# Router logits from the sum itself in four column groups, with the norm's row factors and gains applied later

### What does this kernel compute?

```python
x = x + merge_mixers(o_a, o_b, o_c, lp)                 # ends with @ w_out
x = x + hier_moe(rms_norm(x, lp['norm_ffn']), lp)       # top-1 of 4 groups, then top-2 of 4 experts in it

def rms_norm(x, g):
    y = x * lax.rsqrt(jnp.mean(x * x, axis=-1, keepdims=True) + EPS)
    return y * g
```

### What was edited?

The norm's three factors (row, gain, and what needs them) are taken apart. TensorE turns `x1` as it is; the gain is multiplied in where VectorE stores a turned job (`m.feat`, one value per feature); the logits are summed from that and multiplied by the row factor `rstd` where the bias is added. The logit product has the router weights (padded to 32 columns by GpSimd) as weights and 320 token columns moving; four feature tiles go to four groups of 32 output partitions, summed by a product with `fold`. The turning jobs go feature by feature instead of row tile by row tile, with the logit products of a feature set between. The squares are summed per chunk (`squares`), three of four within `phase_out`. ScalarE writes `h2` as `x1` times `rstd`, without the gain, and the experts get the gain in `split_x`, per 128 features. VectorE's low parts of the first four expert pieces move from `phase_route` into `phase_moe`; ScalarE's high parts stand around Exp. In `stream_split` the loop over all pairs of chunks but the last is written out where there are two pairs, as in `phase_out`, since `squares` needs its chunk's number as a constant; the diff is cut to what else it does.

```diff
...
-            sp.dma_start(gain[:], dram(io["norm_ffn"], 0, (0, P), (1, D))).then_inc(gain_in, 16)
...
         def _(dve):
...
-            dve.sem_inc(free_v, 2)
+            dve.memset(m.ffn_ssq[:], 1.0).then_inc(free_v, 2)
...
-            dve.wait_ge(gain_in, 16)
-            for t in range(3):
-                r = ROWS[t]
-                dve.wait_ge(rooted, t + 1)
-                v.link(dve.reciprocal(rstd[:r, t:t + 1], rms[:r, t:t + 1]))
-                v.link(dve.tensor_scalar(m.h2[:r, t, :], m.x1[:r, t, :], rstd[:r, t:t + 1], None, ALU.mult))
-                v.mark(dve.tensor_tensor(m.h2[:r, t, :], m.h2[:r, t, :], gain[:r, :], ALU.mult))
...
                 act.copy(second[:], acc[c][2][NTS:, :]).then_inc(free_a, 1)
+                if 2 * i + c:
+                    squares(act, m, 2 * i + c - 1)
...
-            act.wait_ge(free_v, 2 + NCH)
-            for t in range(3):
-                r = ROWS[t]
-                act.activation(m.h2[:r, t, :], m.x1[:r, t, :], ACT.Square, accum_out=ssq[:r, t:t + 1]).then_inc(summed, 1)
-                act.wait_ge(summed, t + 1)
-                act.activation(rms[:r, t:t + 1], ssq[:r, t:t + 1], ACT.Sqrt, bias=m.eps[:r, :], scale=1.0 / D).then_inc(rooted, 1)
+def squares(act, m, ch):
+    x = slice(ch * 512, ch * 512 + 512)
+    for t in range(3):
+        r = ROWS[t]
+        last = act.activation(m.h2[:r, t, x], m.x1[:r, t, x], ACT.Square, accum_out=m.ffn_ssq[:r, t, ch:ch + 1])
+    return last
...
-        h2T, rw, rb = sb("rt_h2T", [P, KT, T]), m.rt_w, m.rt_b
+        h2T, rw, rb = sb("rt_h2T", [P, KT, T]), sb("rt_w", [P, KT, 32]), m.rt_b
+        fold2, fold = sb("rt_fold2", [P, 64]), sb("rt_fold", [P, 32])
+        tot, rms, rstd, part = sb("ffn_sum", [P, 3]), sb("ffn_rms", [P, 3]), sb("ffn_rstd", [P, 3]), sb("rt_part", [P, T])
...
+        kps = ctx.enter_context(nc.psum_tensor("rt_kps", [P, 512], F32))
...
-        jobs = [(t, k0) for t in range(3) for k0 in (0, 4, 8, 12)]
...
+        summed, totalled, rooted, scale_ready, scaled = n_("summed"), n_("totalled"), n_("rooted"), n_("scale_ready"), n_("scaled")
+        w_ready, folded, part_made, part_ready = n_("w_ready"), n_("fold_ready"), n_("part_made"), n_("part_ready")
+        jobs = [(t, k0) for k0 in (0, 4, 8, 12) for t in range(3)]
...
             for t in range(3):
+                sp.wait_ge(scaled, t + 1)
...
         def _(pe):
-            turn_with_gain_pe(pe, m, lambda t, k: m.h2[:ROWS[t], t, k * P:(k + 1) * P], tps, jobs, lambda e, n: None, turned, stored)
-            pe.wait_ge(m.rt_in, 16 * 7)
+            def logits_of(k0):
+                pe.wait_ge(stored, 3 * (k0 // 4) + 3)
+                for j in range(4):
+                    mm = pe.matmul(kps[32 * j:32 * j + 32, :T], rw[:, k0 + j, :], h2T[:, k0 + j, :], start=(k0 == 0), stop=(k0 == KT - 4))
+                return mm
+            for n, (t, k0) in enumerate(jobs):
+                r = ROWS[t]
+                if n >= 2:
+                    pe.wait_ge(stored, n - 1)
+                for j in range(4):
+                    mm = pe.transpose(tps[:, n % 2, j * P:j * P + r], m.x1[:r, t, (k0 + j) * P:(k0 + j + 1) * P], m.const("ident")[:r, :r])
+                mm.then_inc(turned, 1)
+                if n == 5:
+                    pe.wait_ge(w_ready, 1)
+                if n % 3 == 2 and n > 3:
+                    logits_of(k0 - 4)
+            logits_of(KT - 4).then_inc(part_made, 1)
+            pe.wait_ge(folded, 1)
+            pe.wait_ge(part_ready, 1)
...
-                pe.wait_ge(stored, 4 * t + 4)
-                for k in range(KT):
-                    mm = pe.matmul(lps[:r, t, :20], h2T[:, k, t * P:t * P + r], rw[:, k, :], start=(k == 0), stop=(k == KT - 1))
-                mm.then_inc(logits, 1)
+                pe.matmul(lps[:r, t, :20], part[:, t * P:t * P + r], fold[:, :20], start=True, stop=True).then_inc(logits, 1)
...
         def _(act):
-            for n in range(RING):
+            def split(n):
...
+            squares(act, m, 3).then_inc(summed, 1)
+            act.wait_ge(totalled, 1)
+            act.activation(rms[:], tot[:], ACT.Sqrt, bias=m.eps[:], scale=1.0 / D).then_inc(rooted, 1)
+            act.wait_ge(scale_ready, 1)
+            for t in range(3):
+                r = ROWS[t]
+                act.activation(m.h2[:r, t, :], m.x1[:r, t, :], ACT.Copy, scale=rstd[:r, t:t + 1]).then_inc(scaled, 1)
+            split(0)
+            split(1)
...
             act.activation(ex[:], ex[:], ACT.Exp).then_inc(exps, 1)
+            split(2)
+            split(3)
+        @block.gpsimd
+        def _(pool):
+            p = Chain(pool, pool_step)
+            I = m.const("ident")
+            p.link(pool.memset(rw[:], 0.0))
+            pool.wait_ge(m.rt_in, 16 * 7)
+            pool.tensor_copy(rw[:, :, :20], m.rt_w).then_inc(w_ready, 1)
+            p.link(pool.tensor_tensor(fold2[:], I[:, :64], I[:, 64:], ALU.add))
+            pool.tensor_tensor(fold[:], fold2[:, :32], fold2[:, 32:], ALU.add).then_inc(folded, 1)
...
+            g0 = FEAT_AT["norm_ffn"][0]
             for n, (t, k0) in enumerate(jobs):
+                r = ROWS[t]
                 dve.wait_ge(turned, n + 1)
-                dve.tensor_copy(h2T[:, k0:k0 + 4, t * P:t * P + ROWS[t]], view(tps[:, n % 2, :], (P, 4), (1, ROWS[t]))).then_inc(stored, 1)
-            for n in range(RING):
-                dve.wait_ge(m.ex_high, n + 1)
-                split_low(dve, m.low[n][:], m.ring[n][:], m.high[n][:]).then_inc(m.ex_low, 1)
+                tt(h2T[:, k0:k0 + 4, t * P:t * P + r], view(tps[:, n % 2, :], (P, 4), (1, r)), view(m.feat[:, g0 + k0:], (1, 4), (0, r)), ALU.mult).then_inc(stored, 1)
+                if n == 5:
+                    dve.wait_ge(summed, 1)
+                    red(tot[:], m.ffn_ssq[:], AX_X, ALU.add).then_inc(totalled, 1)
+                if n == 7:
+                    dve.wait_ge(rooted, 1)
+                    dve.reciprocal(rstd[:], rms[:]).then_inc(scale_ready, 1)
+            dve.wait_ge(part_made, 1)
+            dve.tensor_copy(part[:], kps[:, :T]).then_inc(part_ready, 1)
+            dve.wait_ge(scale_ready, 1)
+            dve.wait_ge(logits, 3)
...
-                dve.wait_ge(logits, t + 1)
-                v.mark(tt(lg[:r, t, :], lps[:r, t, :4], rb[:r, :4], ALU.add))
-                v.mark(tt(view(le[:r, 4 * t, :], (1, 16)), lps[:r, t, 4:20], rb[:r, 4:], ALU.add))
+                for out, cols in ((lg[:r, t, :], slice(0, 4)), (view(le[:r, 4 * t, :], (1, 16)), slice(4, 20))):
+                    v.mark(dve.scalar_tensor_tensor(out=out, in0=lps[:r, t, cols], scalar=rstd[:r, t:t + 1], in1=rb[:r, cols], op0=ALU.mult, op1=ALU.add))
...
                 act.wait_ge(x_made, w * 4 + (q + 1))
-                split_high(act.copy, view(XTh[:, 4 * q, :], (1, 512)), (A if q < 2 else B)[:, q % 2, :]).then_inc(x_high, 1)
+                for j in range(4):
+                    k = 4 * q + j
+                    last = act.activation(XTh[:, k, :].bitcast(F32R), (A if q < 2 else B)[:, q % 2, j * P:(j + 1) * P], ACT.Copy, scale=m.feat[:, g0 + k:g0 + k + 1])
+                last.then_inc(x_high, 1)
...
                 dve.wait_ge(x_high, w * 4 + (q + 1))
-                split_low(dve, view(XT[:, 4 * q, :], (1, 512)), (A if q < 2 else B)[:, q % 2, :], view(XTh[:, 4 * q, :], (1, 512))).then_inc(x_low, 1)
+                for j in range(4):
+                    k = 4 * q + j
+                    last = dve.scalar_tensor_tensor(out=XT[:, k, :].bitcast(F32R), in0=(A if q < 2 else B)[:, q % 2, j * P:(j + 1) * P],
+                                                    scalar=m.feat[:, g0 + k:g0 + k + 1], in1=XTh[:, k, :], op0=ALU.mult, op1=ALU.subtract)
+                last.then_inc(x_low, 1)
...
+            for n in range(RING):
+                split(0, n)
...
```

22 lines of the change are left out of this document (11 added, 11 removed).

### Where does the old version spend its time?

How to read it: one execution, slowest core, us unless ns; L and a number is a source line. 1 busy time by engine, 2 the same in 40 slices (tenths; PEclk the granted TensorE clock), 3 DMA queues, 4 the chain that set the end, 5 groups by cost and what they waited for, 6 DMA issues and landing times. The chain is left out here.

```text
span 1881.8 us, 28202 instructions
## 1 busy us (share of the span) xinstructions
PE 1566.4 (83%) x9370; PEld 1240.5 (66%) x9370; DVE 1160.4 (62%) x1622; ACT 812.6 (43%) x1000; POOL 253.0 (13%) x347
## 2 busy tenths in 40 slices
PE   3799999989969978886234799659999999999997
PEld 2799997555557755554113577547877887787785
DVE  5243332554434566555996542657888888788788
ACT  4122221343425524443104331325675676676575
POOL 0100003343020035652600000010000000000000
PEclk9899999999966779988567799569999999999999
DMA  5854458999533458995001842148998998898896
GB/s 161 221 148 136 128 151 149 169 163 143 75 79 97 184 113 195 213 205 122 3 4 42 246 164 85 56 161 293 368 361 295 359 362 308 321 376 309 314 371 254
DMA packets 325414, 371.79 MB, mean 198 GB/s; under 512 B 193846, under 2 KB 227923, under 8 KB 314851
## 3 DMA queue, kind: packets, MB, share of 16 engines
q1 hardware_dynamic: 309650, 327.71, 57.7%
q0 software_dynamic: 14544, 43.01, 10.2%
q10 hardware_dynamic: 1152, 0.26, 0.1%
HBM read 362.84 MB, written 19.47 MB: 203 GB/s over the span
## 5 line engine op out<-in xcount | busy, mean ns | idle before, releaser
L154 DVE TENSOR_TENSOR w_low<-w_raw,w_high 128x2048 fp32r<-128x2048 f32 x212 | 484.8, 2290 | 138.5 <-ACT w_high L150 137.5
L150 ACT CAST w_high<-w_raw 128x2048 fp32r<-128x2048 f32 x212 | 404.3, 1911 | 228.9 <-PE ex_A L161 92.1
L159 PE MATMUL ex_A<-w_high,ex_XT_high 128*128 128x512 f32 x512 | 203.6, 398 | 0.0
L161 PE MATMUL ex_A<-w_high,ex_XT 128*128 128x512 f32 x512 | 202.4, 395 | 0.0
L160 PE MATMUL ex_A<-w_low,ex_XT_high 128*128 128x512 f32 x512 | 202.2, 395 | 0.0
L159 PE MATMUL proj_acc<-w_in_high,hT_high 128*128 128x296 f32 x448 | 135.5, 302 | 14.4 <-DVE w_in_low L154 14.4
L446 POOL DMA_DIRECT2D cmp_pages<-in_cache_kv_cmp x128 | 87.2, 686 | 389.0 <-issue 389.0
L160 PE MATMUL proj_acc<-w_in_low,hT_high 128*128 128x296 f32 x448 | 135.5, 302 | 0.0
L161 PE MATMUL proj_acc<-w_in_high,hT_low 128*128 128x296 f32 x448 | 135.2, 302 | 0.0
L569 PE MATMUL cmp_zps<-cmp_xT,cmp_w1s 128*128 128x512 f32 (+1 forms) x288 | 119.2, 569 | 10.3 <-DVE cmp_xT L623 6.7
L154 DVE TENSOR_TENSOR w_in_low<-w_in_slot,w_in_high 128x1184 fp32r<-128x1184 f32 x56 | 76.5, 1389 | 81.4 <-ACT w_in_high L150 81.4
(11 more groups left out here) (520 smaller groups left out, 2836.6 us busy)
## 6 DMA issues: line engine op xcount, KB each, us to landing
w_raw<-in_expert_w SPq DMA_DIRECT2D x196, 1024.0 KB, 5.6
w_in_slot<-in_w_in SPq DMA_DIRECT2D x56, 592.0 KB, 4.8
cmp_pages<-in_cache_kv_cmp POOLq DMA_DIRECT2D x128, 128.0 KB, 8.0
cmp_pages<-in_cache_kv_cmp SPq DMA_DIRECT2D x128, 128.0 KB, 6.9
w_raw<-in_w_out SPq DMA_DIRECT2D x16, 1024.0 KB, 7.5
sel_k_rows<-in_cache_kv_sel POOLq DMA_DIRECT2D x64, 128.0 KB, 3.8
sel_k_rows<-in_cache_kv_sel SPq DMA_DIRECT2D x64, 128.0 KB
sel_v_rows<-in_cache_kv_sel SPq DMA_DIRECT2D x64, 128.0 KB, 3.7
```

Source lines behind the costliest of these rows:

```text
L150: return copy(high.bitcast(F32R), x)
L154: return dve.tensor_tensor(low.bitcast(F32R), x, high, ALU.subtract)
L159: pe.matmul(out, r(a_high), r(b_high), start=start, stop=False)
L161: return pe.matmul(out, r(a_low), r(b_high), start=False, stop=stop)
```

### How long did it take before?

| | |
|---|---|
| median of three runs | 1888.9 us (1888.11 to 1889.89) |
| the profiled execution | 1883.43 us, its span 1881.8 us |
| TensorE busy | 1566.4 us, 83% of the span |
| VectorE busy | 1160.4 us, 62% |
| ScalarE busy | 812.6 us, 43% |
| GpSimd busy | 253.0 us, 13% |
| DMA | 371.79 MB, 198 GB/s in the mean |

### What was expected?

One chain of small steps from 1174.5 to 1253.4, 78.9 us, was taken to set the time. Terms 13.5 + 11.7 - 0.3 + 1.6 - 1.0 - 1.5 = 24.0 saved from 1888.9 gave 1865 us, range 1857 to 1877.

### What happened to the run time?

Faster: a run takes 1.2% less time than it did.

The changed kernel takes **1865.2 us** (median of 4 runs, 1863.6 to 1869.8) where the kernel before took 1888.5 beside it: a ratio of 0.9882, 95% interval 0.9861 to 0.9904, which is 22.3 us, from 18.1 to 26.2. The forecast was 1865. It came out of a sum in which one step had the wrong sign, so the size is better than its reasons, as the stretches show.

A forecast was written before the change was run, and what follows sets the result against it.

The forecast's parts named there:

- Points 1 to 3: Before the expert stage: norm off the path, 13.5 us saved; turning and logits, 11.7 saved; ScalarE late for Exp, 0.3 lost.
- point 2: Routing's turning and logits: narrow products in four column groups between turning jobs take 15.4 us against 27.1, 11.7 saved.
- Point 4: Start of the expert stage: moved low parts, quicker gather and turning in small pieces bring the first weight product 1.6 us earlier.
- M: Time of VectorE's first instruction of the expert stage, from which later times are counted; forecast at about 1206.9 us.
- Point 5: TensorE's clock at the first expert products: may start at half rate after waiting, 0 to 2.5 us, taken as 1.0 lost.
- Point 6: Turning x in every expert item: 16 more banks in smaller pieces on ScalarE and VectorE, mostly covered, 1.5 us lost.
- the first rival: The expert stage takes it back: late low parts delay loads, or turning lies wholly on the path (1876 us); chance 0.14.
- Column groups that don't pay: Rival in the routing logits: narrow products between transposes run alone, 5.6 to 14.5 us lost, 1871 to 1880; chance 0.06.
- The stage's start is on the path: Answers the rival that something else, such as loads, starts the expert products and half the gain goes: 1877 us, chance 0.05.
- No item was added: Answers the slower rival: rounding moves a token, a group passes 128 and one more 157 us item runs, 2022 us; chance 0.03.

The follow-up runs named there:

- the third profile: The changed kernel once more, unaltered, profiled a third time beside the kernel before: median 1862.1 us, ratio 0.9877 to the kernel before.
- Dummies: Changed kernel plus dummy TensorE products while waiting for the gather and behind each quarter of the turning: ratio 0.9905 to the kernel before.

### Why was the prediction right, and where not?

**Points 1 to 3 held**, within 0.7 us each: 13.7 for 13.5, 12.35 for 11.7, 0.46 for 0.3. The rows they were priced by are the rows that came: three squares of 0.6, a set of four narrow products at 0.75 for the 0.8 of the earlier trace rows (at clock 1.00 here, at 0.68 in the mean there). The 0.7 by which point 2 did better are two terms: up to the last turned job stored 11.4 us for 11.9, and 0.9 for 1.4 in the folding, less 0.3 more for the six small instructions.

**Point 4 failed**: 1.6 saved became 5.4 lost. The step is "The gather then has the DMA engines nearly to itself ... I take 5.5, so M + 12.3". The sign that I had set for it, a first gather under 7 us, came out at 10.6. I asked of VectorE's moved low parts only when VectorE would be free, and not who works beside them. Three things went wrong in the one sentence. GpSimd's pause and indirect DMA wait for the end of a low part each: 1.9 and 1.9 us, of which 0.4 is gained in the gap between them. And as the gather is late, the first low part ends before it is issued, and the loads, which I had at M + 8.2 behind a gather under way since M + 6.8, start in the same moment: 7.6 us from the descriptors to the landing, nearly as before, not 5.2. And the 5.5 had no gather behind it. The 3.9 of the earlier trace rows, called a gather's there, comes from a view of eight transfers, the five gathers and three stores of `h2_rows`. The gathers by themselves (view of `ex_token`):

```profile
L2327 POOL DMA_INDIRECT proj<-h_rows,ex_token x5: 967/972/1079, 1238.5 to 1771.9; - x5
...
DMA to landing us min/median/max: 7.4/7.6/8.9
```

None took less than 7.4 us. The lower end that I expected of the run with the loads held back, 3.9, has the same fault. For a gather of 8.85 us the prediction gave M + 22.9; M + 27.0 is 4.1 later: 3.3 by the rows, 0.6 by gate products at half clock, 0.2 by the turning.

Put GpSimd's work ahead of VectorE's and the first two go, as the run with the signal behind the gather shows: rows at M + 13.2, which is my M + 12.3 and the 0.8 by which 6.3 exceeds 5.5. (There the loads start 2.7 us behind the descriptors; the order that I had in mind, 0.4 us, no run has.) Its first product came at 22.7, not 20.0: low parts that end at M + 17.0 instead of 14.9, turning of 4.2 behind them as priced, and gate products at half clock.

The Trainium skill ("SBUF — State Buffer", Who interferes with whom) says that a VectorE instruction with two inputs in SBUF keeps a GpSimd instruction from running that reads SBUF, for the whole of its length. The pause is such a case, 2.10 for 0.18, and agrees. The same section infers that this kind of subtraction leaves GpSimd's making of descriptors alone; here that took 2.94 and 3.06 us beside the low parts and 1.08 behind VectorE's idle time, and the measurement decides. Which part of the instruction waits, the reading of the row numbers from SBUF or the rest, no run separates. The rule stood there to be asked of every VectorE instruction that I moved, and the trace of before had such pairs side by side. In the state space's stage GpSimd and VectorE work at once on operands in SBUF until 938; the same VectorE sum up to then, and afterwards with GpSimd idle:

```profile
L1711 DVE TENSOR_TENSOR s_H<-s_H,s_parts x7: 996/997/999, 908.8 to 935.0; 128x512 f32<-128x512 f32 x7
...
L1711 DVE TENSOR_TENSOR s_H<-s_H,s_parts x8: 691/692/693, 939.4 to 959.3; 128x512 f32<-128x512 f32 x8
```

It took 1.00 us beside GpSimd and 0.69 alone.

**Point 5 was mis-sized** within its bounds: 2.4, the upper end (0 to 2.5), where I took 1.0; the third profile had 1.3. Dummies bring it back. **Point 6** is not contradicted, but no run can tell 1.5 us of loss from none there; that the expert stage takes it back, the first rival, is out, as the small pieces left out changed nothing behind the first Silu that one execution can show.

**The rivals.** Column groups that don't pay: the price I gave, 5.6 to 14.5 us, is right for a kernel without them (5.9 measured), and the change has them working. The stage's start is on the path: what was gained or lost at the gather came out at the first Silu in every run, within the 2 us by which the profiles of one kernel differ. No item was added: four items, at most 620.3 us.

**So the total** was right by luck, since two misses met: 8.4 us too much for the start of the expert stage (points 4 and 5), and some 4 us saved where I had forecast nothing. To the first Silu I had forecast 25.5 us, and 17.8 came in the first two profiles, 18.4 in the mean of three. The 22.3 of the first comparison hold that, 0.7 from the output projection that I did not foresee, and some 3 us of which no run tells what is the change's and what is chance. That the stages ahead of the change end at 1172 in the mean of eleven profiles and at 1178 in that of three is left open; both ranges (1163 to 1179, 1174 to 1182) overlap.

### What carries over to other kernels?

When an instruction moves on one engine, list what the other engines do in its new place, not only what waits for it: four subtractions, harmless in a wait of VectorE, cost some 4 us (27.0 against 22.7 to the first product) because GpSimd's two smallest instructions stood beside them. When a price is taken from a view of a tile, see that only the instruction in question is in it: a store's 3.9 us passed for a gather's. If a gather through GpSimd is on the path, have its descriptors made first, let long VectorE work and bulk loads start behind a signal from an operation that GpSimd executes after the gather (a signal right behind its issue comes too early), and then place the VectorE work around the arrival of the rows. Judge a change of 1% by stretches between fixed points of the profile, several executions of each kernel, rather than by one pair of totals.

### What did the runs show of the hardware?

- A GpSimd instruction beside a VectorE subtraction with two SBUF operands of 128x2048 float32 is held up until the subtraction ends: the 1x1 product took 2.10 us for 0.18 and ended 0.04 us behind it, the indirect DMA took 2.94 to 3.06 for 1.08 and ended 0.96 us behind it, beside the next subtraction.
- A gather of 128 rows of 8 KB needs 5.2 us from the end of its descriptors alone or with loads of 1 MB that start 2.7 us behind them, and 7.2 to 7.9 when the loads start before the descriptors are made; a float32 product of 128x32 weights and 320 columns takes 0.58 us alone and 0.19 as one of four column groups, both at clock 1.00.
- The moment at which TensorE's clock changes between 0.50 and 1.00 moves by up to some 2.5 us between executions of the same instructions (5.5 and 2.8 us behind the first product in two profiles of the changed kernel): from the first product to the first Silu it took 15.33, 15.29 and 14.19 us in three profiles of the changed kernel, and the same logit products 17.37 and 16.04 us.
